# Setup, first norm and the first two output blocks of a two-layer backbone in one block

**Trace summary.** How to read it: one execution, slowest core, us unless ns; L and a number is a source line. 1 busy time by engine, 2 the same in 40 slices (tenths; PEclk the granted TensorE clock), 3 DMA queues, 4 the chain that set the end, 5 groups by cost and what they waited for, 6 DMA issues and landing times. The chain is left out here.

```text
span 1594.9 us, 30099 instructions
## 1 busy us (share of the span) xinstructions
PE 1433.9 (90%) x13220; PEld 1176.9 (74%) x13220; DVE 891.9 (56%) x1271; ACT 594.9 (37%) x945; POOL 112.7 (7%) x113
## 2 busy tenths in 40 slices
PE   4398999799999598999999999899999998799998
PEld 2176667677897286777777888678887777799998
DVE  3338753453553527454556322679776664688844
ACT  2414544222221314333334311454463553455534
POOL 0000000132242000000000000000001330000000
PEclk8599998799999798999999999899999999899999
DMA  5621110043315132355555222132343003366653
GB/s 196 173 85 53 54 53 28 15 140 130 135 57 167 22 106 80 107 156 167 172 159 157 85 106 85 54 93 81 105 122 117 1 2 119 120 176 183 181 175 106
DMA packets 170764, 172.24 MB, mean 108 GB/s; under 512 B 15270, under 2 KB 135946, under 8 KB 170634
## 3 DMA queue, kind: packets, MB, share of 16 engines
q1 hardware_dynamic: 169328, 169.33, 35.0%
q10 hardware_dynamic: 1306, 0.99, 0.2%
HBM read 169.26 MB, written 1.05 MB: 107 GB/s over the span
## 5 line engine op out<-in xcount | busy, mean ns | idle before, releaser
L306 DVE TENSOR_TENSOR w_lo<-w_raw,w_hi 128x2048 fp32r<-128x2048 f32 (+1 forms) x99 | 225.3, 2275 | 289.7 <-ACT w_hi L296 289.5
L578 PE MATMUL bank<-h,w_hi 128*128 128x512 f32 (+2 forms) x1032 | 361.1, 350 | 24.7 <-issue 12.8
L582 PE MATMUL bank<-h,w_lo 128*128 128x512 f32 (+2 forms) x1032 | 351.8, 341 | 0.0
L581 PE MATMUL bank<-h,w_hi 128*128 128x512 f32 (+2 forms) x1032 | 351.8, 341 | 0.0
L296 ACT ACTIVATE w_hi<-w_raw 128x2048 fp32r<-128x2048 f32 (+1 forms) x99 | 188.0, 1899 | 293.1 <-PE bank L578 189.9
L578 PEld LDWEIGHTS bank<-h,w_hi 128*128 128x128 f32 (+1 forms) x1032 | 198.6, 192 | 63.7 <-issue 43.4
L581 PEld LDWEIGHTS bank<-h,w_hi 128*128 128x128 f32 (+1 forms) x1032 | 198.9, 193 | 23.3 <-issue 2.9
L582 PEld LDWEIGHTS bank<-h,w_lo 128*128 128x128 f32 (+1 forms) x1032 | 198.5, 192 | 22.1
L596 DVE SCALAR_TENSOR_TENSOR acc<-bank,params,acc 128x510 f32<-128x510 f32 (+3 forms) x272 | 172.0, 645 | 69.5 <-ACT acc L1331 44.0
L578 PE MATMUL bank<-h_hi,w_hi_hyb 128*128 128x512 f32 (+1 forms) x184 | 78.6, 427 | 21.1 <-PEq L492 17.3
L1331 ACT ACTIVATE acc<-bank,params 128x512 f32<-128x512 f32 (+1 forms) x88 | 47.5, 579 | 128.2 <-DVE ffn_g_lo L1348 49.8
(11 more groups left out here) (370 smaller groups left out, 2593.4 us busy)
## 6 DMA issues: line engine op xcount, KB each, us to landing
w_raw<-in_mod_w SPq DMA_DIRECT2D x48, 1024.0 KB, 5.2
w_raw<-in_ffn_up SPq DMA_DIRECT2D x88, 512.0 KB, 5.4
w_raw<-in_ffn_down SPq DMA_DIRECT2D x22, 1024.0 KB, 4.9
w_raw<-in_ssm_w_in SPq DMA_DIRECT2D x20, 1024.0 KB, 5.3
w_raw<-in_hyb_w_in SPq DMA_DIRECT2D x9, 1024.0 KB, 5.2
w_raw<-in_ssm_w_out SPq DMA_DIRECT2D x8, 1024.0 KB, 4.8
w_raw<-in_hyb_w_in SPq DMA_DIRECT2D x8, 256.0 KB, 4.8
w_raw<-in_hyb_w_out SPq DMA_DIRECT2D x4, 512.0 KB, 6.9
```

The lines of the kernel that those rows point to most:

```text
L306: dve.tensor_tensor(lo, raw, hi.bitcast(F32), ALU.subtract).then_inc(k.lo_done.sem, 1)
L578: mm = pe.matmul(out, wh, xh, start=(start and n == 0), stop=False)
L581: pe.matmul(out, wh, xl, start=False, stop=False)
L582: mm = pe.matmul(out, wl, xh, start=False, stop=(stop and n == last))
```

**Starting point.**

- timed runs: 1600.83 us median (1598.17 to 1604.87)
- profiled execution: 1596.68 us, its span in the trace 1594.9 us
- PE busy: 1433.9 us (90%)
- DVE, ACT busy: 891.9 us (56%), 594.9 us (37%)
- PE busy in 0 to 64 us of the span: 25.59 us
- PE busy in 64 to 1595 us: 1408.31 of 1531 us
- DMA: 172.24 MB, 108 GB/s over the span

**Reference program.**

```python
for i in range(DEPTH):                      # DEPTH = 2
    sh1, sc1, gt1, sh2, sc2, gt2 = split(silu(c) @ mod_w[i] + mod_b[i], 6)        # mod_w[i]: 1024 x 6144
    csh1, csc1, cgt1, csh2, csc2, cgt2 = split(silu(c_ctx) @ mod_w[i] + mod_b[i], 6)
    h_lat = rms_norm(x, norm_mix_g[i]) * (1 + sc1) + sh1
    h_ctx = rms_norm(y_ctx, norm_mix_g[i]) * (1 + csc1) + csh1
    # layer 0: h @ hyb_w_in (1024 x 3104) -> windowed attention || gated DeltaNet -> hyb_w_out
    # layer 1: Mamba-2 mixer
    # then: gated residual, second modulated norm, ConvFFN, gated residual
return rms_norm(x, final_g)
```

**Change tried.** The setup and the first norm become one stage, `stage_start`. The constants and the two conditioning vectors are loaded and waited for apart from the other parameter rows. The four modulation groups go into four buffers of 2 MB each, with no wait before their issue; in the order of the queue groups 0 and 1 come first, then two loads of `hyb_w_in`, then groups 2 and 3, then two more loads. The root of the mean square is taken on 128 x 128 elements and spread by matmuls; the eight normed blocks `xn` are written before the modulation is finished, and ScalarE and VectorE take half each of the modulated block. TensorE computes the first two output blocks of `hyb_w_in` inside the stage, for each block of features as it comes, in two banks; `stage_hyb_attention` begins at the third. The diff, cut; of the two old functions, and of context lines inside the new one, only what the new one shares with them is shown.

```diff
 
 ROWS = [
-    [("norm_mix_g", 16), ("norm_ffn_g", 16), ("final_g", 8), ("mod_b0", 48), ("c_ctx", 8), ("c", 8), ("ssm_norm_g", 16)],
+    [("norm_mix_g", 16), ("norm_ffn_g", 16), ("final_g", 8), ("mod_b0", 48), ("ssm_norm_g", 16)],
     [("mod_b1", 48), ("dn_conv", 60), ("dn_norm_g", 1)],
...
     g, half = divmod(m, 2)
     n = mod_batch(g)
     a, b = MOD_BATCHES[n]
-    load = k.mod_load[m]
-    await_load(k, pe, load)
+    if g < len(k.mod_early):
+        pe.wait_ge(k.mod_in[g], 32)
+        w = k.mod_early[g][:, 4 * half:4 * half + 4, :]
+    else:
+        load = k.mod_load[m]
+        await_load(k, pe, load)
+        w = k.stream.raw[:, load % 2, :].rearrange("p (k n) -> p k n", k=4)
     if half == 0 and g == a and n > 0:
         pe.wait_ge(k.mod_out, n)
-    w = k.stream.raw[:, load % 2, :].rearrange("p (k n) -> p k n", k=4)
...
-def stage_setup(k, a):
...
-def stage_norm(k, layer, which, t0, hT, lT, first, mods=()):
...
+def stage_start(k, a, hT, lT, first, xtok, rows, crow, sq, acc, r, xnorm):
...
+        def x_bank(c):
+            return k.pb[c % 6]
+
+        def h(c):
+            return xtok[:, c % 4, 0:T]
+
+        def xn(c):
+            return xnorm[:, c, :]
+
+        def load_mod(sp, g):
+            for half in range(2):
+                r = a["mod_w"][0].rearrange("(h k p) n -> h p k n", k=4, p=P)[half]
+                sp.dma_start(k.mod_early[g][:, 4 * half:4 * half + 4, :], r[:, :, g * 512:g * 512 + 512]).then_inc(k.mod_in[g], 16)
 
         @block.sync
         def _(sp):
+            for t in range(T // P):
+                s = a["ctx"] if t < 2 else a["x"]
+                sp.dma_start(xtok[:, t, :], s[0, (t % 2) * P:(t % 2) * P + P, :]).then_inc(k.s_in, 16)
+            for g in range(2):
+                load_mod(sp, g)
             issue_loads(k, sp, first + 2)
+            for g in range(2, n_mod):
+                load_mod(sp, g)
+            issue_loads(k, sp, first + 4)
+
...
         @block.scalar
         def _(act):
+            act.dma_start(k.base[:, :], a["k_base"]).then_inc(k.s_early, 16)
+            act.dma_start(crow[0:8, :], flat(a["c_ctx"])).then_inc(k.s_early, 16)
+            act.dma_start(crow[8:16, :], flat(a["c"])).then_inc(k.s_early, 16)
...
+            act.wait_ge(k.s_turn.sem, k.s_turn.at(1))
+            act.wait_ge(k.s_set, 1)
+            act.activation(k.condpad[:, :, 14:16].rearrange("p k s -> p s k"),
+                           k.pb[6][:, 0:16].rearrange("p (s k) -> p s k", s=2), ACT.Silu).then_inc(k.s_cond, 1)
             for c in range(KD):
+                act.wait_ge(k.s_copy.sem, k.s_copy.at(c + 1))
                 if c >= 2:
                     act.wait_ge(acc_done.sem, acc_done.at(c - 1))
+                act.activation(sq[:, c % 2, :], k.xT[:, c, :], ACT.Square).then_inc(sq_done.sem, 1)
+            act.wait_ge(k.s_rows, 16 * k.n_rows)
+            act.activation(k.dncol[32:48, 2:3], k.dncol[32:48, 0:1], ACT.Exp).then_inc(k.s_exp, 1)
+            act.activation(k.smcol[0:2 * SH, 2:3], k.smcol[0:2 * SH, 0:1], ACT.Exp).then_inc(k.s_exp, 1)
             act.wait_ge(sum_done.sem, sum_done.at(1))
+            act.activation(r[:, :], k.pb[6][:, 0:P], ACT.Sqrt, bias=k.eps[:, 0:1], scale=1.0 / D).then_inc(root_done.sem, 1)
+            split_hi(k, act, first)
+            split_hi(k, act, first + 1)
             mod_row(k, act, 0)
+
+            def high(c):
+                act.wait_ge(hl_done.sem, hl_done.at(c + 1))
+                act.wait_ge(h_done.sem, h_done.at(c + 1))
+                act.activation(hT[:, c, :], h(c), ACT.Copy).then_inc(hi_done.sem, 1)
+
+            act.wait_ge(hl_done.sem, hl_done.at(1))
             for c in range(KD):
+                if c >= 4:
+                    act.wait_ge(lo_done.sem, lo_done.at(c - 3))
+                act.activation(h(c)[:, 0:LC], xn(c)[:, 0:LC], ACT.Identity, bias=k.mod[:, 0, c, 0:1],
+                               scale=k.gain[:, 0, 0, c, 0:1]).then_inc(h_done.sem, 1)
+                if c >= 1:
+                    high(c - 1)
+            high(KD - 1)
 
         @block.tensor
         def _(pe):
+            pe.wait_ge(k.s_early, 48)
+            pe.transpose(k.pb[6][:, 0:16], crow[0:16, :], k.ident[0:16, 0:16]).then_inc(k.s_turn.sem, 1)
+            pe.wait_ge(k.s_in, 16 * (T // P))
+            for c in range(KD):
+                if c >= 6:
+                    pe.wait_ge(k.s_copy.sem, k.s_copy.at(c - 5))
+                for t in range(T // P):
+                    mm = pe.transpose(x_bank(c)[:, t * P:t * P + P], xtok[:, t, c * P:c * P + P], k.ident)
+                mm.then_inc(k.s_turn.sem, 1)
+            pe.wait_ge(k.s_set, 4)
+            pe.wait_ge(k.s_cond, 1)
+
             def modulate(g):
                 mod_products(k, pe, 2 * g)
                 mod_products(k, pe, 2 * g + 1)
 
+            modulate(0)
+            pe.wait_ge(k.s_rows, 16 * k.n_rows)
+            pe.wait_ge(k.s_copy.sem, k.s_copy.at(KD))
+            for t, parts in enumerate(ROWS):
+                n = sum(c for _, c in parts)
+                pe.transpose(k.pb[t][:, 0:n], rows[0:n, t, :], k.ident[0:n, 0:n]).then_inc(k.s_turn.sem, 1)
+            pe.matmul(k.pb[6][:, 0:AH + SH], k.ones[0:1, :], k.sinkrow[0:1, :], start=True, stop=True).then_inc(k.s_turn.sem, 1)
+            modulate(1)
             pe.wait_ge(acc_done.sem, acc_done.at(KD))
+            pe.wait_ge(k.s_copy.sem, k.s_copy.at(NX + 1))
+            for t in range(T // P):
+                mm = pe.matmul(k.pb[6][32 * t:32 * t + 32, 0:P], k.ones[:, 0:32], acc[:, t * P:t * P + P], start=True, stop=True)
+            mm.then_inc(sum_done.sem, 1)
+            modulate(2)
+            pe.wait_ge(recip_done.sem, recip_done.at(1))
+            for t in range(T // P):
+                mm = pe.matmul(k.pb[5][:, t * P:t * P + P], bc(k.ident[:, 32 * t:32 * t + 1], [P, P]), r[:, :], start=True, stop=True)
+            mm.then_inc(spread_done.sem, 1)
+            modulate(3)
             mod_turn(k, pe, 0)
+            ns = k.stream.plan[first][1]
+            pe.wait_ge(k.hi_done.sem, ns + 1)
+            pe.wait_ge(k.lo_done.sem, ns + 1)
+            wh = k.whi[:, ns % 2, :].rearrange("p (k n) -> p k n", k=KD)
+            wl = k.wlo[:, ns % 2, :].rearrange("p (k n) -> p k n", k=KD)
+            for c in range(KD):
+                pe.wait_ge(hi_done.sem, hi_done.at(c + 1))
+                pe.wait_ge(lo_done.sem, lo_done.at(c + 1))
+                for m in range(2):
+                    w = slice(m * P, m * P + P)
+                    mm = split_matmuls(pe, k.pb[m][:, :], [(wh[:, c, w], wl[:, c, w], hT[:, c, :], lT[:, c, :])],
+                                       start=(c == 0), stop=(c == KD - 1))
+                    if c == KD - 1:
+                        mm.then_inc(mm_done.sem, 1)
 
         @block.vector
         def _(dve):
+            def add(c):
                 dve.wait_ge(sq_done.sem, sq_done.at(c + 1))
                 if c == 0:
                     dve.tensor_copy(acc[:, :], sq[:, 0, :]).then_inc(acc_done.sem, 1)
                 else:
                     dve.wait_ge(acc_done.sem, acc_done.at(c))
                     dve.tensor_tensor(acc[:, :], acc[:, :], sq[:, c % 2, :], ALU.add).then_inc(acc_done.sem, 1)
+
+            for c in range(KD):
+                dve.wait_ge(k.s_turn.sem, k.s_turn.at(c + 2))
+                dve.tensor_copy(k.xT[:, c, :], x_bank(c)[:, :]).then_inc(k.s_copy.sem, 1)
+                if c >= 1:
+                    add(c - 1)
+            add(KD - 1)
+            for t, parts in enumerate(ROWS):
+                n = sum(c for _, c in parts)
+                dve.wait_ge(k.s_turn.sem, k.s_turn.at(KD + t + 2))
+                dve.tensor_copy(k.par[:, t * P:t * P + n], k.pb[t][:, 0:n]).then_inc(k.s_copy.sem, 1)
+            dve.wait_ge(k.s_turn.sem, k.s_turn.at(NX + 2))
+            dve.tensor_copy(k.bcast[:, :], k.pb[6][:, 0:AH + SH]).then_inc(k.s_copy.sem, 1)
+            dve.wait_ge(k.s_exp, 2)
+            dve.tensor_scalar(k.dncol[32:48, 3:4], k.dncol[32:48, 2:3], -1.0, None, ALU.mult).then_inc(k.s_copy.sem, 1)
+            dve.tensor_scalar(k.smcol[0:2 * SH, 3:4], k.smcol[0:2 * SH, 2:3], -1.0, None, ALU.mult).then_inc(k.s_copy.sem, 1)
             dve.wait_ge(root_done.sem, root_done.at(1))
+            dve.reciprocal(r[:, :], r[:, :]).then_inc(recip_done.sem, 1)
+            split_lo(k, dve, first)
+            dve.wait_ge(spread_done.sem, spread_done.at(1))
+            for c in range(KD):
+                dve.tensor_tensor(xn(c), k.xT[:, c, :], k.pb[5][:, :], ALU.mult).then_inc(xn_done.sem, 1)
+            split_lo(k, dve, first + 1)
             mod_bias(k, dve, 0)
+
+            def low(c):
+                dve.wait_ge(hi_done.sem, hi_done.at(c + 1))
+                dve.tensor_tensor(lT[:, c, :], h(c), hT[:, c, :].bitcast(F32), ALU.subtract).then_inc(lo_done.sem, 1)
+
+            for c in range(KD):
+                dve.wait_ge(xn_done.sem, xn_done.at(c + 1))
+                if c >= 4:
```

(142 more changed lines are left out.)

15 lines of the change are left out of this document (removed).

**Predicted.** TensorE bounds the kernel, except at its beginning, where it waits for loads. The first two output blocks end near 63 instead of 87.4 us, about 1.5 us goes to the border: 23 us less, 1578 us, range 1570 to 1589 us.

**Outcome.** New time over old: 0.9874, so faster.

| | before | after |
|---|---|---|
| timed runs | 1602.85 us median (1598.17 to 1610.01, 4 runs) | 1583.20 us median (1579.43 to 1587.52, 4 runs) |
| ratio after to before | | 0.9874, 95% interval 0.9827 to 0.9922 |
| profiled execution, span | 1596.68 us, 1594.9 us | 1587.52 us, 1585.4 us |
| first product with hyb_w_in | 73.56 us | 51.28 us |
| 49th, thus the third output block | 87.37 us | 66.53 us |

The kernel is 19.7 us faster by the medians, and the interval leaves 12 to 28 us. In the traces the attention's preparation is 18.1 us earlier.

A forecast was written before the change was run, and what follows sets the result against it.

The forecast's parts named there:

- What bounds the start: Kernel start: TensorE idles behind modulation loads through two buffers until 51.73 us; back to back, the loads land at 42 us.
- The line of transfers: Loads before the last modulation product: 31 us at 354 GB/s, 10 us for hyb_w_in pieces at 211, 1 us start.
- The early condition: TensorE's first wait at the start, 15.59 us for the last small parameter load; named as idle, without a term.
- From the last weights to the first product: After the loads: 5 us to gain and shift, 2 us for the first block's parts, first product near 49 us.
- Two blocks in step: First two output blocks: TensorE sets the pace, 13.8 us, first 6 us at half clock, ending near 63 us.
- the border: End of the first two output blocks: TensorE waits for the copies of both banks, about 1.5 us.
- keeps such a lead: Rest of the kernel: TensorE hardly rests, so what brings the first two output blocks' end forward is kept to the end.
- The other side: Start: small loads land only when 14 MB of queued weights are through, near 42 us; first product at 75 us, 1603 us.

**Why the prediction held, and where its sum was off.**

The prediction was 1578 us, 23 us below the 1600.83 us of before. The median came out at 1583.2 us, inside the range of 1570 to 1589 us; that is 19.7 us below the 1602.85 us measured for the kernel before beside it. In the traces the lead at the attention's preparation is 18.1 us (97.3 instead of 115.4 us), and that is the figure to hold against the 23 us.

**What bounds the start.** The prediction said that TensorE is idle at the beginning, behind modulation loads that pass one by one through two buffers, and that back to back the last of them lands at about 42 us. It did so at 42.63 us. This is the main cause, the largest single part of the gain. The first product with hyb_w_in moved from 73.56 to 51.28 us, 22.3 us; 9.1 us of it is the end of the last modulation product (53.7 to 44.6 us), and 13.2 us the chain from there to the first product (19.9 to 6.7 us). With the waits of two half loads in flight put back alone, the first product came 9.1 us later, the attention's preparation 9.5 us later, and the kernel took 0.9952 of the time before, instead of 0.9874. With the first group's products held as well until all small loads and token copies are done, it took 0.9995: nothing was left. Both figures belong to the new order of the queue, in which two loads of hyb_w_in stand ahead of groups 2 and 3: with both waits in place the last modulation product ended at 61.2 us, 7.5 us later than before the change. What two buffers cost with the old order and the shorter chain wasn't run.

**The line of transfers.** The estimate took 354 GB/s for wide rows and 211 for the pieces of 64 columns; the trace shows 356 to 413 and 218. At these rates the bytes that the sum counted would have been through before 42 us. But more bytes passed: behind group 3 the next load of hyb_w_in, issued at 30.34 us, was already under way, and by 42.63 us about 13.9 MB had been moved, where the sum had 13.0. That the landing came out within 0.6 us is two errors that cancel, so in part luck. With rows of 256 columns in place of the pieces of 64 the group 3 weights were there 3.5 us earlier and the first product 3.1 us earlier, so this line sets when the start can end. The Trainium skill, "DMA: Bandwidth & Descriptors", Specifications, asks for at least 512 B per transfer for full rate. The pieces here have 256 B, and by that rule they fall short of it; the trace agrees (218 against 356 to 413 GB/s).

**The early condition.** The prediction named TensorE's first wait (15.59 us, for the last small load) among what holds it back, and gave it no term in its sum. That was right: with the four buffers kept and the first group's products held back, the kernel took 0.9881 of the time before, and its first product came 0.8 us later, less than two executions of the same code differ (1.2 us). An early start of the products pays only where a product must free a buffer for a load: there it was worth 6.8 us.

**From the last weights to the first product: a step that missed.** The estimate was 5 us to gain and shift plus 2 us for the first block, and the first product at 49 us. It took 8.7 us from the landing (42.63 to 51.28 us): 5.7 us to gain and shift (48.3 us) and 3.0 us for the first block. The prediction had sum, root and the normed blocks in the shadow of the loads. Sum and root were; the normed blocks weren't. The root was ready to be spread at 27.0 us, but the products that spread it stand behind those of group 2 in TensorE's program, which waited for their weights until 35.93 us. So VectorE made the normed blocks from 40.93 to 45.8 us and then its second weight split (2.29 us from 45.72 us), and came to the shift at 47.92 us, where the turned sums were ready at 46.3 us. So the first product hung on the landing of group 2 and not of group 3: in four kernels with the four buffers and the blocks in step it came 15.2 to 15.4 us after group 2's products began. Spreading the root ahead of group 2's products wasn't tried.

**Two blocks in step.** That TensorE sets their pace was right: 13.9 us against 13.8. A block of features came every 1.02 us, where it came every 1.65 us before; over eight blocks that makes 5.0 us of the 13.2 us by which the chain is shorter (worked out, not run by itself). With the first two output blocks computed only once all eight blocks of features are there, the first product came 7.4 us later but the attention's preparation only 3.0 us later.

**The step that failed: the border.** The prediction put 1.5 us there, for the copies of the two banks. The copy of the first cost 1.37 us as said, but the second waited for another 2.50 us, behind VectorE's weight split, ScalarE's weight split and a mask made from constants that are loaded only when the stage begins. Before, TensorE had the 13.8 us of the first two output blocks to cover the load of the constants after the stage began; the change had taken this work into the stage ahead. With the mask moved behind the split the stall was gone, and the way from the first product to the attention was 2.8 us shorter. The first product 2.3 us late and this stall of 2.5 us are what separates the 23 us forecast from the 18.1 us by which the trace leads at the attention's preparation. That TensorE, busy from there on, keeps such a lead was right: it was still 18.2 us at 309 us of the trace before.

**The other side.** The feared case was that the small loads starve behind 14 MB of queued weights until 42 us. They didn't: the turn of the parameter rows at 19.72 us waited for VectorE's copy of the tokens, not for a load. The Trainium skill, "DMA: Bandwidth & Descriptors", Queues, rings and completion order, says that each DMA engine takes the queues that have work in turn, a packet at a time; the trace agrees, as ScalarE's small loads, issued up to 10.4 us, were in by 19.7 us, in the middle of a line that is full from 3 to 43 us.

**What to carry to other kernels.**

Before pricing a load queue, ask what releases each issue: with two buffers the product that frees one is in the chain, with buffers of their own bytes and piece size set when they land, and work done earlier ahead of the landing then brings nothing. Then look at what stands behind a product that waits for a load in the same engine's program: here the spreading of the root did, and with it 4.9 us of VectorE's work that was meant to be hidden. When work is moved from one stage into the one ahead, look at what it used to hide in the stage it left: here a load of constants, first in another engine's order, cost 2.5 us of the gain. And a prologue is worth pricing by its own marks, since the later stages, the same program in both kernels, took 8.4 us of an 18.2 us lead away in one pair of traces.

**What the runs showed of the hardware that was not expected.**

- The same pause of TensorE had two outcomes. After 2.50 us of idle time before the fourth output block the kernel after went on at full clock (1.00 from 74.7 to 78.7 us); after 2.30 us at the same place another execution had a granted clock of 0.57 from 75 to 79 us and lost some 1.4 us on the way to the attention.
- Loads in pieces of 256 B moved 218 GB/s with all engines busy, where the same two loads in rows of 1 KB moved about 348.
- Four executions of the kernel after had mean granted clocks of 0.951, 0.954, 0.955 and 0.956 and spans of 1585.4, 1582.4, 1579.7 and 1577.6 us: the longer the span, the lower the clock, and the spread of 8 us is close to half of the gain. That the clock makes the whole of the difference is argued from this order, not shown.
